# Eight modulation groups of the second layer weighed by VectorE beside the even projection

**Trace summary.** One profiled execution on the slowest core, in us unless ns is written; L12 is line 12 of the kernel. 1 busy time (PEld: TensorE's weight loads), 2 busy tenths in 40 slices (PEclk: granted clock), 3 DMA queues, 4 the chain that ended last, 5 costly groups with the idle time before them and its releaser, 6 DMA issues. The chain is left out here.

```text
span 2830.3 us, 51152 instructions
## 1 busy us (share of the span) xinstructions
PE 2681.0 (95%) x21429; PEld 2078.3 (73%) x21429; DVE 1403.9 (50%) x2215; ACT 993.2 (35%) x1764; POOL 392.4 (14%) x336
## 2 busy tenths in 40 slices
PE   8987989999999999899999999999997888999998
PEld 7764654544544886666899999997886777788887
DVE  6665542322323514744576666754454554543445
ACT  4234331111112224255443333235374545433223
POOL 0014120000000401344100000000004564100000
PEclk9999999999999999999999999999999999999999
DMA  6547819999994222020112121212210000232232
GB/s 257 202 146 281 302 60 393 417 411 418 417 410 205 67 62 66 3 62 27 46 50 74 59 82 67 74 60 64 90 37 33 4 4 30 93 100 95 90 103 74
DMA packets 142282, 391.54 MB, mean 138 GB/s; under 512 B 17431, under 2 KB 75706, under 8 KB 129306
## 3 DMA queue, kind: packets, MB, share of 16 engines
q1 hardware_dynamic: 129866, 200.24, 20.8%
q10 hardware_dynamic: 12240, 188.75, 16.0%
HBM read 382.41 MB, written 5.77 MB: 137 GB/s over the span
## 5 line engine op out<-in xcount | busy, mean ns | idle before, releaser
L2513 PE MATMUL ps<-mlp_h_high,mlp_w_high 128*128 128x384 f32 (+2 forms) x512 | 171.9, 336 | 0.0
L2513 PE MATMUL ps<-mlp_h_high,mlp_w_low 128*128 128x384 f32 (+2 forms) x512 | 171.2, 334 | 0.0
L2513 PE MATMUL ps<-mlp_h_low,mlp_w_high 128*128 128x384 f32 (+2 forms) x512 | 171.1, 334 | 0.0
L2513 PE MATMUL ps<-mlp_x_high,mlp_w_high 128*128 128x384 f32 x456 | 154.0, 338 | 4.6 <-DVE mlp_x_low L2419 2.5
L2513 PE MATMUL ps<-mlp_x_low,mlp_w_high 128*128 128x384 f32 x456 | 152.9, 335 | 0.0
L2513 PE MATMUL ps<-mlp_x_high,mlp_w_low 128*128 128x384 f32 x456 | 152.8, 335 | 0.0
L2142 DVE TENSOR_TENSOR hT<-hT,ps 128x512 f32<-128x512 f32 x128 | 79.1, 679 | 92.5 <-PE ps L1968 92.5
L4152 PE MATMUL ps<-odd_x_high,conv_w_parts 128*128 128x512 f32 (+1 forms) x448 | 120.1, 356 | 0.0
L1973 PE MATMUL ps<-e_wg,aT 128*64 128x512 f32 x512 | 112.6, 592 | 2.6 <-DVE e_sel L2110 2.6
L1973 PE MATMUL ps<-e_wu,aT 128*64 128x512 f32 x512 | 113.4, 595 | 0.0
L2017 PE MATMUL ps<-ring,e_hidT 128*64 128x512 f32 x512 | 113.4, 595 | 0.0
(11 more groups left out here) (650 smaller groups left out, 6795.4 us busy)
## 6 DMA issues: line engine op xcount, KB each, us to landing
mlp_ring<-in_mlp_w_dram SPq DMA_DIRECT2D x64, 1024.0 KB, 5.1
e_wg<-in_w_gate_dram ACTq DMA_DIRECT2D x15, 4096.0 KB, 16.2
e_wu<-in_w_up_dram ACTq DMA_DIRECT2D x15, 4096.0 KB, 15.1
ring<-in_w_down_dram ACTq DMA_DIRECT2D x15, 4096.0 KB, 13.4
ring<-in_ada_w_dram SPq DMA_DIRECT2D x16, 2048.0 KB, 8.3
h_rest<-in_ada_w_dram SPq DMA_DIRECT2D x26, 512.0 KB, 4.9
ring<-in_w_in_dram SPq DMA_DIRECT2D x6, 2048.0 KB, 10.6
proj_ring<-in_even_w_in_dram SPq DMA_DIRECT2D x8, 1024.0 KB, 5.2
```

The source lines that it names most:

```text
L2513: last = pe.matmul(out, wp, xp, start=start and i == 0, stop=stop and i == 2, skip_group_check=True)
```

**Old kernel.**

- time, median of 3 runs: 2832.3 us (2824.46 to 2832.76)
- the profiled execution: 2832.32 us, span 2830.3 us
- TensorE matmul busy: 2681.0 us (95%)
- VectorE busy: 1403.9 us (50%)
- ScalarE busy: 993.2 us (35%)
- VectorE busy in 945 to 1085 us (even projection): 30.1 of 140 us
- TensorE busy in the same stretch: 139.3 of 140 us

**Reference program.**

```python
for layer in range(DEPTH_2):          # 2 layers; ada_w is (2, 1024, 6 * 1024)
    ml = [m[:, None, :] for m in jnp.split(jax.nn.silu(c) @ ada_w[layer] + ada_b[layer], N_MOD, axis=-1)]
    mc = jnp.split(jax.nn.silu(c_ctx) @ ada_w[layer] + ada_b[layer], N_MOD, axis=-1)
    a_lat = modulate(rms_norm(h_lat, norm1_w[layer]), ml[0], ml[1])
    a_ctx = modulate(rms_norm(h_ctx, norm1_w[layer]), mc[0], mc[1])
    # layer 0: even_mixer, whose first step is a @ even_w_in (1024 x 2240); layer 1: odd_mixer
```

**Change tried.** Groups 16 to 23 are weighed by VectorE beside the even projection, by a second object of the class that already weighs groups 0 to 7. The recurrent attention multiplies no group; the copy and the fold of groups 12 to 15 stand in it. The even projection has seven banks for its products instead of eight, and a fold and a finish at its end. The pieces of weights lie in two rooms of `aT`, free once the low parts of the inputs are written. A piece is asked for by SyncE ahead of a weight tile when its room is free before a given unit. The order and shares of the pieces beside the first projection are changed as well.

```diff
+        def asked_for(j):
+            first = [p for p, panel in enumerate(panels) if panel[0] == j][0]
+            return min(ends[j - slots], panels[first - parts][2] - 1)
...
                 if stream:
-                    stream.pieces_before(sp, j)
+                    stream.pieces_until(sp, asked_for(j))
                 sp.wait_ge(full, ends[j - slots])
...
+                if twice and u == len(units) - 1:
+                    stream.fold(pe, 1)
...
+                if twice and u == len(units) - 1:
+                    if me == "dve":
+                        stream.finish(eng, 1, stream.first, Modulation.BATCH, 1, True)
+                if twice and me == "act" and u == stream.summed_at(stream.pairs - 1) + 1:
+                    stream.copy(eng, 2 * stream.pairs)
...
+    def through(self, u):
+
+        return min(sum(self.shares[:u + 1]), 16 * self.pairs)
+
+    def unit_of(self, count):
+
+        return [u for u in range(len(self.shares)) if self.through(u) >= count][0]
+
+    def summed_at(self, pair):
+        return min(self.unit_of(16 * (pair + 1)) + 3, len(self.shares) - 1)
+
+    def before(self, q):
+        earlier = [i for i in range(q) if self.order[i] == self.order[q]]
+        return 4 * (earlier[-1] + 1) if earlier else 0
...
+    def pieces_until(self, sp, unit):
+
+        while self.fetched < len(self.order) and (unit is None or not self.before(self.fetched) or self.unit_of(self.before(self.fetched)) < unit):
+            self.fetch_piece(sp, self.fetched)
+            self.fetched += 1
...
-    ROOMS = "FKIGAFKIGAFKGIAG"
-    BEFORE_JOB = {2: (5,), 3: (6, 7, 8), 4: (9, 10, 11), 5: (12, 13, 14), 7: (15,)}
-    SUMMED_AT = (9, 16, 25, 35)
+    ORDER = "FKIGAFKIGAGAIGAA"
+    SHARES = [0 if u < 1 else 1 if u // 4 in (4, 7) else 3 if u % 4 == 1 else 2 for u in range(36)]
...
+class ModulationLate(Weighed):
+
+    ORDER = "AB" * 8
+    SHARES = [0] + [1 if u in range(26, 32) else 3 if u % 2 == 0 else 1 for u in range(1, 42)]
+    at, late = 0, "AB"
+
+    def __init__(self, E, c):
+        flat = E.aT[:].rearrange("p k t -> p (k t)").rearrange("p (r k h n) -> p r k h n", r=3, k=2, h=2)
+        Weighed.__init__(self, E, c, "ada_late", 1, LAST - Modulation.BATCH, dict(A=flat[:, 0], B=flat[:, 1]), self.ORDER,
+                         [c.enter_context(E.nc.sbuf_tensor("ada_late_sums", [P, 2, 2, 512], FP)), flat[:, 2]], self.SHARES)
...
                 turn_keys(2)
                 attention_sums()
-                modulate()
                 gain(0)
                 turn_keys(3)
                 scores(0)
-                modulate()
                 gain(1)
-                modulate()
+                stream.fold(pe, 2)
                 gain(2)
                 scores(1)
-                modulate()
                 gain(3)
                 outputs(0)
-                modulate()
                 scores(2)
                 outputs(1)
-                modulate()
                 sums(0)
                 outputs(2)
                 scores(3)
-                modulate()
                 sums(1)
                 sums(2)
                 outputs(3)
-                modulate()
                 sums(3)
-                stream.fold(pe, 1)
                 constant_products(E, pe, 5, 8)
...
+        stream = ModulationLate(E, ahead)
...
-        ], ahead=ring, normed=normed, then_fetch=fetch)
+        ], banks=7, ahead=ring, normed=normed, then_fetch=fetch, stream=stream)
```

More of the change, by code:

```diff
@@ L668, in _ @@
             if stream:
-                stream.pieces_before(sp, len(jobs))
+                stream.pieces_until(sp, None)
             if then_fetch:
@@ L876, in _ @@
             def _(pool):
+                stream.clear(pool)
                 normed.beside(pool)
-        if stream:
+        elif stream:
             @block.gpsimd
@@ L1008 @@
 N_MOD, D_FF = 6, 4 * D
[L1010 to L1039, removed]
-    ROOMS = "FKIGAFKIGAFKGIAG"
-    BEFORE_JOB = {2: (5,), 3: (6, 7, 8), 4: (9, 10, 11), 5: (12, 13, 14), 7: (15,)}
-    SUMMED_AT = (9, 16, 25, 35)
-    TURNED_UNITS = (16, 17, 18, 19, 28, 29, 30, 31)
-    def sums_room(self, c):
-        self.sums[0] = c.enter_context(self.E.nc.sbuf_tensor("ada_sums", [P, 2, 2, 512], FP))
@@ new lines, with __init__ @@
+FIRST, LAST = 8, 16
+class Weighed:
+    def __init__(self, E, c, tag, layer, first, rooms, order, sums, shares):
+        sem = lambda x: E.sem(f"{tag}_{x}")
+        self.E, self.layer, self.first, self.rooms, self.order, self.sums, self.shares = E, layer, first, rooms, order, sums, shares
+        self.pairs = len(order) // 4
+        self.pick = c.enter_context(E.nc.sbuf_tensor(f"{tag}_pick", [P, 63], FP))
+        pieces = E.d["ada_w_2"][layer].rearrange("(k p) (i h n) -> i p k h n", p=P, h=2, n=512)
+        self.piece = lambda q: pieces[first // 2 + q // 4][:, 2 * (q % 4):2 * (q % 4) + 2]
+        self.piece_in = {room: sem(f"piece_{room}") for room in rooms}
+        self.cleared, self.silus, self.added, self.full, self.copied, self.folded, self.biased = (
+            sem(x) for x in ("cleared", "silu", "added", "full", "copied", "folded", "biased"))
+    def through(self, u):
[7 more added lines that the diff above has]
+        return 4 * (earlier[-1] + 1) if earlier else 0
@@ L1050, in fetch_piece @@
     def fetch_piece(self, sp, q):
[L1051 to L1054, removed]
+        room = self.order[q]
+        if self.before(q):
+            sp.wait_ge(self.added, self.before(q))
         for k in range(2):
             sp.dma_start(self.rooms[room][:, k], self.piece(q)[:, k]).then_inc(self.piece_in[room], 16)
+    def pieces_until(self, sp, unit):
+        while self.fetched < len(self.order) and (unit is None or not self.before(self.fetched) or self.unit_of(self.before(self.fetched)) < unit):
+            self.fetch_piece(sp, self.fetched)
+            self.fetched += 1
@@ L1058, in first_pieces @@
     def first_pieces(self, sp, x_low):
-        for q in range(4):
+        self.fetched = 0
+        for q, room in enumerate(self.order[:len(self.rooms)]):
+            if room in self.late and room not in self.order[:q] and not any(r in self.late for r in self.order[:q]):
+                sp.wait_ge(x_low, KT)
             self.fetch_piece(sp, q)
[L1061 to L1086, removed]
+            self.fetched += 1
     def weigh(self, dve, u):
-        done = sum(self.share_of(v) for v in range(u))
-        for m in range(min(done, 64), min(done + self.share_of(u), 64)):
+        for m in range(self.through(u - 1) if u else 0, self.through(u)):
             pair, k, s = m // 16, m % 16 // 2, m % 2
             q = 4 * pair + k // 2
-            room = self.ROOMS[q]
-            w, total, c = self.rooms[room][:, k % 2], self.sums[pair % 2][:, s], self.cs[:, k, 30 + s:31 + s]
+            room = self.order[q]
+            w, total, c = self.rooms[room][:, k % 2], self.sums[pair % 2][:, s], self.c_of(k, s)
@@ L1098, in weigh @@
             if m % 4 == 0:
-                dve.wait_ge(self.piece_in[room], 32 * (1 + len([i for i in range(q) if self.ROOMS[i] == room])))
+                dve.wait_ge(self.piece_in[room], 32 * (1 + self.order[:q].count(room)))
             if k == 0:
@@ L1107, in weigh, with beside, add_partitions @@
             last.then_inc(self.added, 1)
+    def beside(self, pe, u):
+        for pair in range(self.pairs):
+            if self.summed_at(pair) == u:
+                self.add_partitions(pe, pair)
+    def add_partitions(self, pe, pair):
+        if pair == 0:
+            pe.wait_ge(self.cleared, 3)
+        pe.wait_ge(self.added, 16 * (pair + 1))
+        for half in range(2):
+            for s in range(2):
+                at, row = 32 * (2 * half + s), 2 * (self.first + 2 * pair + half) + s
+                last = pe.matmul(self.E.ps[at:at + 32, 7 * BANK:8 * BANK], self.pick[:, 31 - row:63 - row], self.sums[pair % 2][:, s, half, :],
+                                 start=(pair == 0), stop=False, tile_position=(0, at), skip_group_check=True)
+        last.then_inc(self.full, 2)
     def clear(self, pool):
@@ L1117, in silu, with c_of, copy @@
         for s, name in enumerate(("c_2", "c_ctx_2")):
-            act.activation(self.cs[:, :, 30 + s], self.E.vcol[:, VEC_AT[name]:VEC_AT[name] + KT], ACT.Silu).then_inc(self.silus, 1)
+            act.activation(self.cs[:, :, self.at + s], self.E.vcol[:, VEC_AT[name]:VEC_AT[name] + KT], ACT.Silu).then_inc(self.silus, 1)
+    def c_of(self, k, s):
+        return self.cs[:, k, self.at + s:self.at + s + 1]
+    def copy(self, act, count):
+        act.wait_ge(self.full, count)
+        act.activation(self.rows[:], self.E.bank(7), ACT.Copy).then_inc(self.copied, 1)
@@ new lines, in fold, with finish @@
+    def fold(self, pe, nth):
+        pe.wait_ge(self.copied, nth)
+        for n in range(4):
+            last = pe.matmul(self.E.bank(7)[:, 32 * n:32 * n + 32], self.rows[:, n * P:(n + 1) * P], self.E.fold, start=True, stop=True)
+        last.then_inc(self.folded, 1)
```

(73 more changed lines are left out.)

**After the run.** The kernel now needs 1.1% more time.

The changed kernel takes 2861.8 us (median of four runs, 2858.3 to 2864.5) beside 2831.3 us before. The ratio is 1.0112, 95% interval 1.0091 to 1.0132: slower by about 32 us (30.5 us by the medians). The profiled execution has a span of 2862.8 us. The forecast of 2839 us had the direction, and its range ended at 2854 us.

A forecast was written before the change was run, and what follows sets the result against it. TensorE and VectorE were taken to alternate in the recurrent attention, and a loop of requests, transfer and weighing to outlast TensorE's tile time in the even projection: 2832.3 - 8.5 + 15 = 2839 us, range 2826 to 2854.

The forecast's parts named there:

- By busy time it fits, by order it doesn't: Even projection: some 75 us of VectorE operations fit into 155 us with about 40 us of work, but waits close a loop.
- The round of 19 to 20 us against 16.5 us of TensorE: Even projection: transfer and high part, low parts, evacuations and eight weighings total 19 to 20 us; TensorE needs 16.5.
- The first tile 6 us later: Even projection: the first weight tile is asked for some 6 us later than before the change.
- 12 to 17 us lost over five loops: Even projection: the closed loop of request, transfer and weighing loses 12 to 17 us over five rounds.
- a slack of about 9 us: Even projection: about 9 us of slack stands against the loop's loss and the later first tile.
- 15 us for the stage: Even projection: the loss taken into the forecast for the whole stage, 15 us.
- Four sums of 1 us: Even projection: four partition sums of about 1 us come on top of the loop's loss.
- 3 us for the last copy, fold and finish: Even projection: the last copy, fold and finish come on top of the loop's loss, 3 us.
- 8.5 us gained in the recurrent attention: Recurrent attention: without its eight multiplications, VectorE's recurrence starts about 2 us earlier and the chain behind it shortens; 8.5 us off.
- Nothing for the new order of pieces in the first projection: First projection: the changed order of weight pieces was given no gain or loss.
- The way to the other side: Even projection: pieces don't delay tiles, three panels of slack swallow the loop, sums and fold cost at most 5 us; 2827 us.

**Why the direction was right and the size wrong.**

**The main cause.** The kernel got slower because SyncE, ahead of each weight tile of the even projection, waited for VectorE to have weighed up to the last but one unit of the old tile, while VectorE, in the order of its own program, stood waiting for the new tile before it could weigh on. VectorE's weighing, the request, the transfer and VectorE's wait formed one closed loop of 21 to 23 us a tile, and TensorE needs 16.9 us. The even projection grew from 156.8 to 202.0 us. With one piece a tile asked for after the tile instead of before it, and all else the same, it took 170.3 us and the kernel 2833.0 us instead of 2861.8 us. Nothing was gained even so: with that order, and with constant products that held TensorE's clock up in the recurrent attention, the kernel took as long as before (ratio 0.9995, interval 0.9980 to 1.0010).

**By busy time it fits, by order it doesn't: right.** The prediction said that 75 us of weighing fit into VectorE's idle time, but that requests, transfer and weighing close a loop. VectorE was idle for 8.9 to 11.4 us in every round, waiting for the high part of a tile that had been asked for too late, while TensorE waited 32 us in all for VectorE.

**The round of 19 to 20 us against 16.5 us of TensorE: too short.** Four rounds measured 20.6 to 23.1 us, the fifth 27.1 us, and TensorE's own time for a tile was 16.9 us, in the fifth round 19.5 us. The parts that the prediction listed (6 to 7, 2.3, 1 and 9.1 us) add up to 18.4 to 19.4 us, not 19 to 20. The transfer with the high part was put at 6 to 7 us and took 8.0 to 9.4 us for the first five tiles, because 1 MB of pieces was on its way ahead of the tile; the sixth, with no piece asked for in the 4 us ahead of it, took 6.1 us. With the pieces cut to an eighth it took 6.0 to 6.6 us in five cases of six, and four of the rounds 18 to 20 us.

**The first tile 6 us later: half of what it was.** Measured from the start of the stage it came 12.3 us later. The prediction priced the weighings by the first projection, eight of them at 9.1 us. The eight ahead of the first request took 15.5 us (3.48, 4.54, 2.06 and 5.42 us), 6.4 us more, while GpSimd rewrote `hT` (20 of 20 us busy between 942 and 962 us).

**12 to 17 us lost over five loops, 6 us at the start, a slack of about 9 us against both, 15 us for the stage: this is the term that failed.** The sixth request came 38.7 us later than before (12.3 at the start, 26.4 over the five rounds), and behind it the stage took another 6.5 us more: 45.2 us. The slack of about 9 us, the three panels that VectorE works ahead, was to be taken off the loss, and nothing of it was left at the end. It covers low parts and not sums. TensorE stood 14.3 us in one piece for the sum of the third pair of groups, whose last weighing ends VectorE's round, and the sixth request had to wait for TensorE behind that stop; the prediction had no wait for a sum. Another 10.4 us went to low parts. That the sum ate the slack is read from the order of these rows; no run took the sum away alone. With 45 us in the place of 15 the prediction would have come to 2869 us.

**Four sums of 1 us, and 3 us for the last copy, fold and finish: the sums were right, the 3 us too many, and the seven banks were left out.** With most of the weighing's length taken away the stage still took 11.1 us more than before. Four partition sums of 1.0 us are in it, and 3.0 us of waiting for a bank. The last copy and fold cost 0.5 us: from the last product of the projection to the first on `glow` it is 1.95 us instead of 1.48 us. The kernel before with seven banks instead of eight showed 2.4 us of that wait by itself and became 0.16% slower (interval 0.03 to 0.29%). The remaining 3.6 us were not taken apart; products at the lower clock are among them (0.83 of full speed between 1042 and 1062 us).

**8.5 us gained in the recurrent attention: 4.0 us.** The chain of outputs and sums did lose its multiplications, but TensorE's clock fell with them: 0.60 of full speed from 270 to 300 us, where it had been 0.94. With 26 products of constants in the gaps (on top of the tile asked for first) the clock was back at 0.94 and the gain was 8.0 us, close to the 8.5 us. The parts of the 8.5 us were 2 us up to the end of VectorE's recurrence and 6.6 us behind it; in that run they were 1.5 us up to the fourth run of the recurrence and 6.4 us behind its start. So the sum was nearly right with the clock held up, and the missing step was that the work taken out had kept the clock up. The Trainium skill, page "TensorE: Matmul & The Clock Gate", section "What's actually happening", has the engine's clock at either half or full speed, 1.2 or 2.4 GHz, by how busy the engine has been. The trace agrees, with the same 16 score products at 1.16 us and at 2.08 us.

**Nothing for the new order of pieces in the first projection: it gave 2.8 us.** That stage took 158.8 us in the changed kernel and in all four experiments built on it, and 161.6 and 161.9 us in the two profiles without it. Most of the gain lies where the kernel before waited 1.4 us for a partition sum and 1.1 us for a low part; neither wait is in the changed kernel's trace.

**The way to the other side** (2827 us, the loop swallowed by three panels of slack, at most 5 us for sums and fold) would have needed a loop shorter than the 16.9 us of TensorE. The kernel with weighings on 32 of 512 columns shows that case: 2828.5 us beside 2828.9 us before. That it lies so near 2827 us is luck: the even projection lost 11.1 us instead of 5, and the recurrent attention gained 3.9 us instead of 8.5.

**What to carry to other kernels.**

Free time on an engine is not enough for moved work. Walk the order of each queue: if the queue that asks for the next tile first waits for the moved work, and the engine that does this work waits for that tile, all of it adds up to one round, and the round has to be shorter than the time that the bottleneck spends on a tile. Ask for the tile that the bottleneck needs first, and for the side work's data after it. And where matrix products are taken out of a stage of short products and waits, read the granted clock there: here half of the gain went to it.

**What the runs showed of the hardware that was not expected.**

- In the recurrent attention TensorE stood idle for 2.8 to 3.2 us between short bursts once the multiplications were gone, and the granted clock between 270 and 300 us was 0.60 instead of 0.94. With the tile asked for first it was 0.66, and 0.94 with 26 constant products in these gaps.
- VectorE's multiply-add on two operands in SBUF took 1.2 us a piece alone and 1.8 to 2.3 us beside GpSimd's products on `hT`. The Trainium skill, page "SBUF — State Buffer", section "SBUF: two separate sides", says that a VectorE instruction with two SBUF inputs and a GpSimd instruction that reads SBUF exclude each other at a shared pair of ports; the times agree with that. With the weighing cut to 32 of 512 columns the first two still took 1.28 us each beside GpSimd, and 0.22 us without it. The delay of about 1.06 us is the one of the full weighing (2.27 beside 1.22 us): it did not shrink with the work. GpSimd's sixteen products on `hT` took 27.8 us beside the full weighing and 22.0 us before the change. No run here took GpSimd's work away.
- With about 1 MB of pieces just ahead of it, a 1 MB weight tile was ready for its low part 8.0 to 9.4 us after its request; without pieces it was ready after 6.1 to 6.5 us (all six tiles before the change).
